# Layer 0 of a two-layer decoder trunk: tiles of 4, 4, 4, 4, 4, 4, 3, 3 and 3 blocks in place of 4 x 7, 1 and 4

**Trace summary.** The page is one execution under the profiler, slowest core; times in us unless marked ns, Lnnn a source line. Parts: engine busy times, 40 slices in busy tenths (PEclk is TensorE's granted clock), DMA queues, the critical chain, the costliest instruction groups (busy, mean ns, idle before and its releaser), DMA issues.

```text
span 1559.0 us, 29836 instructions; the slowest of 8 cores (1533.2 to 1559.0 us)
## 1 busy us (share of the span) xinstructions
PE 1439.2 (92%) x8424; PEld 706.1 (45%) x8424; DVE 859.6 (55%) x1597; ACT 709.6 (46%) x1398; POOL 574.1 (37%) x943
## 2 busy tenths in 40 slices
PE   3989999999999999999998899879877999999974
PEld 2444444444444444444446444434433555554442
DVE  3345455464564563564464446346645676776774
ACT  4234333342443353353233423346554667777662
POOL 2411221421331431422313232134635567566454
PEclk9999999999999999999999999989998999999997
DMA  9994402641822912912807084367786886766542
GB/s 166 178 184 75 108 25 48 93 91 48 129 55 54 147 31 55 164 40 55 109 15 161 30 140 103 110 190 150 144 150 129 198 163 162 202 164 164 157 95 82
DMA packets 158408, 177.84 MB, mean 114 GB/s; under 512 B 112312, under 2 KB 122264, under 8 KB 154536
## 3 DMA queue, kind: packets, MB, share of 16 engines
q1 hardware_dynamic: 149608, 134.12, 35.6%
q0 software_dynamic: 8208, 41.42, 18.6%
q10 hardware_dynamic: 432, 0.41, 0.1%
HBM read 122.27 MB, written 67.78 MB: 122 GB/s over the span
## 4 chain that ended last, share of the span: by engine, by line
PE 79%; DMA 6%; issue 4%; ACT 3%; DVE 3%; POOL 2%; SPq 1%; ACTq 0%; DVEq 0%; POOLq 0%
PE ps L645 42%; PE ps L725 15%; PE ps L741 11%; PE ps L823 5%; PE ps L789 3%; DMA PF<-P 2%; DMA y1s<-wpl 2%; PE ps L652 2%; ACT P L830 1%; ACT L830 1%; DMA XP<-Kc 1%; PE ps L807 1%; PE ps L809 1%; PE ps L691 1%; DMA qT<-qd 0%
## 5 line engine op out<-in xcount | busy, mean ns | idle before, releaser
L645 PE MATMUL ps<-yT,we 128*128 128x512 bf16 (+1 forms) x3456 | 692.2, 362 | 9.2 <-ACT SU L830 4.0
L645 PEld LDWEIGHTS ps<-yT,we 128*128 128x128 bf16 x3456 | 322.5, 98 | 369.2 <-issue 12.0
L741 PE MATMUL ps<-yL,w 128*128 128x512 bf16 (+1 forms) x1096 | 253.3, 383 | 0.8 <-ACT zg L830 0.7
L725 PE MATMUL ps<-wo,big 128*128 128x512 bf16 x1056 | 231.8, 381 | 0.2 <-issue 0.2
L830 ACT ACTIVATE P<-ps,nm 128x128 bf16<-128x128 f32 x512 | 145.1, 372 | 80.2 <-DVE nm L973 79.9
L1303 POOL TENSOR_TENSOR big<-SW,SZ 128x512 bf16<-128x512 f32 (+1 forms) x72 | 102.5, 1423 | 210.9 <-DVE SW L970 206.3
L970 DVE TENSOR_TENSOR h<-ps,h 128x512 f32<-128x512 f32 x130 | 89.2, 686 | 147.5 <-PE ps L725 134.9
L725 PEld LDWEIGHTS ps<-wo,big 128*128 128x128 bf16 x1056 | 103.2, 98 | 124.3 <-issue 4.0
L741 PEld LDWEIGHTS ps<-yL,w 128*128 128x128 bf16 x1096 | 104.1, 99 | 118.9 <-issue 9.2
L973 DVE SCALAR_TENSOR_TENSOR SZ<-SU,cstt,SZ 128x512 f32<-128x512 f32 (+1 forms) x144 | 101.9, 707 | 76.3 <-ACT SZ L830 60.4
L823 PE MATMUL ps<-w,ag 128*128 128x512 bf16 x512 | 128.8, 398 | 1.7 <-DVE ag L970 1.7
(11 more groups left out here) (108 smaller groups left out, 1518.9 us busy)
## 6 DMA issues: line engine op xcount, KB each, us to landing
h<-x_ext SPq DMA_DIRECT2D x33, 512.0 KB, 17.3
h1d<-h SPq DMA_DIRECT2D x32, 512.0 KB, 3.0
h1d<-rowc POOLq DMA_DIRECT2D x32, 512.0 KB, 10.4
h<-h1d SPq DMA_DIRECT2D x32, 512.0 KB, 4.7
out<-h SPq DMA_DIRECT2D x32, 512.0 KB, 3.5
y1d<-y1s SPq DMA_DIRECT2D x33, 256.0 KB, 3.9
yL<-y1d SPq DMA_DIRECT2D x33, 256.0 KB, 5.0
we<-wB POOLq DMA_DIRECT2D x8, 1024.0 KB, 17.6
```

Of the source, the lines that this page charges most:

```text
L645: r = e.matmul(out=ps[:, b, 0:n], lhsT=wk[:, kc, :], rhs=src(kc), start=kc == 0, stop=kc == 7)
L725: r = e.matmul(out=ps[:, bk, :], lhsT=big[:, kc, 128 * st:128 * st + 128], rhs=wo[:, kc, 512 * nh:512 * nh + 512], start=o == 0, stop=o == 15)
L741: r = e.matmul(out=ps[:, b, 0:n], lhsT=wk[:, kc, :], rhs=src(kc), start=kc == 0, stop=kc == 7)
```

**Old kernel.**

| | us |
|---|---|
| time, median of 3 | 1570.45 (1568.42 to 1644.24) |
| span of the profiled execution, slowest core (core 3) | 1559.0 |
| spans of all cores | 1533.2 to 1559.0 |
| TensorE busy | 1439.2 (92%) |
| VectorE busy | 859.6 (55%) |
| ScalarE busy | 709.6 (46%) |
| GpSimd busy | 574.1 (37%) |

**Computes.**

```python
# x (4, 8192, 1024) float32
def even_mixer(y, w_in, w_pool, pool_scale, conv_w, w_out):      # layer 0
    proj = y @ w_in                                  # 1024 -> 6144
    u_a, gate_b, gate_c, h_c, z = jnp.split(proj, [1024, 2048, 3072, 4096], axis=-1)
    pooled = causal_multiscale_pool(u_a.reshape(b, s, 4, 256))   # windows 2, 4, 8, 16
    a = jnp.einsum("bsgc,gcd->bsgd", pooled, w_pool).reshape(b, s, 1024) * pool_scale
    cu = gate_c * h_c
    v = conv_w[2] * cu + conv_w[1] * shift_right(cu, 1) + conv_w[0] * shift_right(cu, 2)
    out = jnp.concatenate([a, gate_b * v], axis=-1) * jax.nn.silu(z)
    return out @ w_out                               # 2048 -> 1024

h = h + even_mixer(rms_norm(h, norm_g[0]), ...)
h = h + odd_mixer(rms_norm(h, norm_g[1]), ...)       # layer 1
return rms_norm(h, final_norm_g)
```

**Modification.** The 33 blocks of layer 0 are divided as 4, 4, 4, 4, 4, 4, 3, 3, 3 in place of 4, 4, 4, 4, 4, 4, 4, 1, 4. There are nine tiles either way, and the first six are the same. The branch of `layer0_steps` for tiles of unlike sizes is gone; the order with DMA transposes now takes tiles of 3 and of 4 blocks: for 4 it gives the steps as before, for 3 the gains of the next tile's last block (n0g) stand ahead of the third output projection, and the second n1s behind it. The last tile keeps its own order, now over 3 blocks.

```diff
--- before.py
+++ after.py
@@ -26,9 +26,10 @@
 HALF_PI = 1.5707963267948966
 
 
-TILE_BLOCKS = [list(range(4 * i, 4 * i + 4)) for i in range(7)] + [[28], [29, 30, 31, 32]]
+NB0 = 33
+TILE_SIZES = (4, 4, 4, 4, 4, 4, 3, 3, 3)
+TILE_BLOCKS = [list(range(sum(TILE_SIZES[:i]), sum(TILE_SIZES[:i + 1]))) for i in range(len(TILE_SIZES))]
 NT0 = len(TILE_BLOCKS)
-NB0 = 33
 UNITS = [("B", j) for j in range(8)] + [("A", c) for c in range(8)]
 KC_ORDER = list(range(8, 16)) + list(range(8))
 
@@ -137,31 +138,21 @@
                     steps.append(("n1y", i, blocks[st - 1]))
             steps += [("n1s", i, blocks[-1]), ("n1T", i, blocks[-2]), ("n1y", i, blocks[-1]), ("n1T", i, blocks[-1])]
             break
-        if len(blocks) != 4 or len(nxt) != 4:
-            rest_T = [("n0T", i + 1, b) for b in rest]
-            for st, b in enumerate(blocks):
-                steps.append(("op", i, b))
-                if st == 0:
-                    steps += [("n0y", i + 1, r) for r in rest]
-                if st >= 1:
-                    steps.append(("n1s", i, blocks[st - 1]))
-                if rest_T:
-                    steps.append(rest_T.pop(0))
-                if st >= 2:
-                    steps.append(("n1T", i, blocks[st - 2]))
-                if st >= 1:
-                    steps.append(("n1y", i, blocks[st - 1]))
-            steps += rest_T
-            late = [[("n1s", i, blocks[-1])] + ([("n1T", i, blocks[-2])] if len(blocks) > 1 else [])
-                    + [("n1y", i, blocks[-1])], [("n1T", i, blocks[-1])]]
-            continue
-
-        steps.append(("op", i, blocks[0]))
-        for r in rest:
-            steps += [("n0y", i + 1, r), ("n0t", i + 1, r)]
-        steps += [("op", i, blocks[1]), ("n1s", i, blocks[0]), ("op", i, blocks[2])]
-        steps += [("n0g", i + 1, r) for r in rest]
-        steps += [("n1s", i, blocks[1]), ("op", i, blocks[3])]
+
+        last = len(blocks) - 1
+        for st, b in enumerate(blocks):
+            if st == last:
+                steps += [("n0g", i + 1, r) for r in rest]
+                if last == 3:
+                    steps.append(("n1s", i, blocks[1]))
+            steps.append(("op", i, b))
+            if st == 0:
+                for r in rest:
+                    steps += [("n0y", i + 1, r), ("n0t", i + 1, r)]
+            if st == 1:
+                steps.append(("n1s", i, blocks[0]))
+        if last == 2:
+            steps.append(("n1s", i, blocks[1]))
 
         steps += [("n1y", i, blocks[0]), ("n1t", i, blocks[0])]
         late = [[] for _ in range(len(blocks) + 1)]
```

**Effect.** The edit hardly moved the run time (+0.44%).

The changed kernel took 1573.74 us (median of 20 runs), the kernel before 1569.13 us beside it (20 runs); the ratio is 1.0044, 95% interval 1.0027 to 1.0062. The forecast was 1557 us. By that ratio the change costs 6.9 us.

A forecast was written before the change was run, and what follows sets the result against it. TensorE was taken to set the end. For tiles 6 to 8, 252.7 us busy plus 7 us new idle time replace 272.7 us, 13.0 us less, the rest unchanged: predicted 1557 us, range 1551 to 1566.

The forecast's parts named there:

- The matmul work: TensorE in tiles 6 to 8: busy 252.7 us after the change, with 0.163 us per matmul over 384 columns.
- the stretch: Tiles 6, 7 and 8 of layer 0, nine blocks, the only part the change acts on; 272.7 us before.
- The idle time by VectorE's pace: Pooling units of three-block tiles: VectorE 2.8 us against TensorE 2.6, output projections late by 3, 3, 1 us, 7 us together.
- no other new idle time: Tiles 6 to 8: the forecast added only 7 us of new idle time to 252.7 us of busy time.
- The sum: Tiles 6 to 8: 272.7 - (252.7 + 7) = 13.0 us less.
- The rest of the program: Everything outside tiles 6 to 8: should stay as it is.
- The rival named in the forecast: Three-block tiles: side engines pace all 24 pooling units at 3.24 us (15 us); about 1577 us; no chance of its own.
- Its other part: Same rival: the shorter output stage lets three transposes land late by 4 us each.

**Why the prediction was wrong.**

The main cause of the measured outcome: in two places a DMA transpose of layer 1's input shares the DMA engines with transfers from GpSimd's queue, and TensorE now has to wait for it. In the last tile this is the last transpose of the blocks of tile 7, which TensorE did before, beside three loads of layer 1's weights and a bias addition (a DMA of 512 KB that adds a bias to a stored block). In tile 6 it is the last transpose of the blocks of tile 5, on the DMA already, beside bias additions; the shorter units bring these closer together (issued 5.9, 5.2 and 4.0 us apart in place of 6.9, 6.9 and 6.1), but that this made the transpose slower was not tried by itself. On the slowest core the two transposes took 28.6 and 20.1 us, where the median before was 3.8. VectorE, whose steps stand in a fixed order, waited 22.7 and 17.9 us for them. The projections that TensorE can still write into the six PSUM banks covered 6.5 and 6.1 us of that, where 9.3 us were covered in a four-block tile, and TensorE idled for 16.2 us in tile 8 and 11.8 us in tile 6. With the weight loads three units later and the bias additions behind tile 6's convolution units, and nothing else changed, the kernel took 1555.7 us (0.9897 of the kernel before) in place of 1573.74 (1.0044).

Point by point:

- **The matmul work was right.** It was put at 252.7 us for the nine blocks, with 0.163 us for each matmul over 384 columns. An undisturbed tile ran 384 such matmuls in 62.56 us, 0.163 each, and TensorE was busy for 251.8 us of the stretch once the weight loads and the bias additions had both been moved. In the changed kernel itself, on the slowest core, the matmuls right after the two waits were slower, 28.81 us for 168 where 27.4 is the undisturbed rate and 34.16 for 200 where 32.6 is, together 3.0 us. The granted clock was 1.00 up to the second wait, 0.50 (1.2 GHz) in its last 10.55 us and in the first 2.45 us of matmuls after it, 0.90 in the next 3 us and 1.00 again from then on; it was 1.00 over the whole stretch of a core without a long wait.
- **The idle time by VectorE's pace was right in kind and mis-sized.** It was interpolated that a pooling unit takes VectorE 2.8 us at 384 columns against 2.6 of TensorE, and that output projections would wait 3, 3 and 1 us. A unit took 2.75 us (products at 794.90 and 797.65), and the waits were 1.60, 1.58 and 1.28 us, 4.5 in place of 7. Where the bias additions had been moved into the pooling units, the first of these waits was 2.33 us.
- **The step that failed: no other new idle time was counted.** The forecast's new idle time was the 7 us at the output projections and nothing else. It put no time on the landing of the transposes that had left TensorE for the DMA, nor on the same transposes in tile 6, which were on the DMA before as well; they cost TensorE 28.0 us of waits on the slowest core. Both were to be seen in the kernel before. The last transpose in its tile 6 took 13.5 us beside two bias additions on the slowest core, and VectorE waited 8.8 us for it. The last tile carries seven weight loads of up to 1 MB in its units 1 to 7, and the last transpose of the tile ahead now falls among them. The rows that the forecast read showed TensorE in a four-block tile without idle time, which hid how near it was to having some.
- **The sum** is then, on the slowest cores of the two profiles: 252.7 of work, 4.5 of waits at the output projections, 28.0 of waits for transposes and 3.0 for the slower matmuls after them, 288.2 us against the measured 287.4, where 259.7 was forecast and 272.7 was there before. These are the slowest cores, 14.7 us apart; the mean of the eight cores rose from 274.0 to 281.7 us, by 7.7 us.
- **The rest of the program stayed as it was.** From the start of layer 1 to the end the slowest core took 562 us before and 560 us after. Layer 1 began on the last of the eight cores at 1005.9 us before and at 1015.1 us after; the measured time rose by 0.44% or 6.9 us, near the mean rise of the stretch and below the 14.7 us between the two slowest profiled cores, which come from one execution each.
- **The rival named in the forecast** (side engines pacing every three-block unit, 1577 us) has a time near the measured one, and was not what happened: the pooling units ran at 2.75 us and not at 3.24. Its other part, three transposes that land late by 4 us each because the output stage is shorter, named the right kind of event in the wrong place: TensorE showed no wait for a transpose at the tile borders, and layer 1's transposes within the tile came late, by 16 and 25 us. That the time is near 1577 us is therefore chance.

How the loss divides was tried one by one. With the weight loads of the last tile three units later the kernel took 1559.87 us (0.9969); with the bias additions of tile 6 moved behind its convolution units, 1566.52 us (0.9986, whose interval holds 1); with the x loads of tile 7 moved, 1575.52 us (1.0043, no gain); with the transposes of the blocks of tiles 5 and 7 put on TensorE and all other traffic left in place, 1553.55 us (0.9917). So the forecast of 1557 us, 0.9915 of the time before, was about that of this tiling without the collisions. That the stretch of the last of these kernels took 259.1 us on a core with no other wait, where 259.7 was forecast, is in part luck: its work was more (254.6 us in place of 252.7, as it transposes seven more blocks on TensorE) and its idle time less (4.5 us in place of 7).

The Trainium skill, page "DMA: Bandwidth & Descriptors", section "Queues, rings and completion order", says that each DMA engine goes round between the queues it has work for and changes only at the end of a packet. The traces agree in kind: in the 28.6 us window packets of both queues passed, two small ones of the transpose for each of GpSimd's queue, which had 6.4 KB on average, while the transpose with x loads behind it on its own queue landed in 3.1 us. By the trace's count they passed two to one, so turns of one packet each are not shown. The size of the packets as the cause was not tried by itself. The same page of the Trainium skill, section "Issuing engines are not separate DMA queues", says that transfers of all issuing engines end up on the same 16 DMA engines; the trace agrees: a transpose issued by SyncE took 20 to 29 us beside transfers issued by GpSimd, and those took 86.1% of the 16 engines' time in the 28.6 us window.

**What to carry to other kernels.**

When work moves from a busy engine to the DMA, look at what else the DMA engines do at the very time when its result is wanted, and take the landing time from there and not from the median. Ask also how long a wait the buffers between the waiting engine and the one that sets the end can cover: smaller pieces make that cover smaller (from 9.3 to 6.5 us here, with matmuls over 384 columns in place of 512). An engine that shows no idle time can be near to having some; the place to see it is the list of waits of the engines that feed it.

**What the runs showed of the hardware.**

- A DMA transpose of 256 KB landed in 3.8 us (median of tiles 1 to 5 before), in 3.1 us with three 512 KB loads behind it on the same queue, in 20.1 us beside bias additions from GpSimd's queue (and those loads), and in 28.6 us beside three weight loads of 1 MB and a bias addition, all from GpSimd's queue.
- The granted clock fell from 1.00 to 0.50 during TensorE's wait of 16.2 us and stayed there for the first 2.45 us of matmuls after it. The matmuls after the waits of 11.8 and 16.2 us took 1.4 and 1.6 us more than at the full rate, so these two waits cost 12% and 10% more than their length.
- With six PSUM banks TensorE went on for 9.3 us of a wait of VectorE with matmuls over 512 columns, and for 6.1 to 6.5 us with 384.
- An input projection over 384 columns ran at three quarters of the time of one over 512 (0.163 and 0.218 us a matmul): no fixed cost of the narrower one can be seen.
- TensorE's wait in tile 6 differed from none to 12.8 us between the cores of one execution, which run the same program.
